# Recurrence of a hybrid decoder step: W times key and gram in one product, D one step later, four pieces of work moved within their steps

## What was changed

The tiles `tokb` (b by token) and `Rb` become one tile `bR`, so that W's two products with them become one of 128 columns in step 1, evicted by two VectorE operations in step 1; the products and the eviction of D move from step 1 to step 2. `DOUBLED` and `allocate` follow. In step 2 TensorE does `pe_first` (L1085) ahead of `pe_post`; in step 4 `pe_first` ahead of a modulation part; in step 7 four state transposes and the modulation transposes come ahead of what waits for `pair_done`. ScalarE does the tail eviction of step 6 ahead of the inverse's. VectorE does the two key products of step 1 ahead of the inverse's addition, and the rest of its preparation of step 1 ahead of the tail and post work.

```diff
@@ pe_rwkv
+            if s == 2:
+                pe_first(pe, B, a, c, d, s)
             if 0 <= c < PAIRS:
                 pe_post(pe, B, c, s)
             if s == 0:
                 pe_prep_in(pe, B, a, 1)
+            if s not in (2, 5):
+                pe_first(pe, B, a, c, d, s)
             if s == 4:
                 pe_late_vector(pe, B, it, 0)
-            if s != 5:
-                pe_first(pe, B, a, c, d, s)
...
+            if 0 <= b < PAIRS and s == 7:
+                pe_sample_states(pe, B, b)
+            if s == 7 and it <= PAIRS:
+                if c >= 0:
+                    pe.wait_ge(S("post_dve"), 3 * c + 3)
+                pe_ada_turn(pe, B, late_vector(it), B.bank[4][:, 256:512], B.adas[2])
             pe_second(pe, B, a, b, c, d, s)
...
-            if s == 7 and it <= PAIRS:
-                if c >= 0:
-                    pe.wait_ge(S("post_dve"), 3 * c + 3)
-                pe_ada_turn(pe, B, late_vector(it), B.bank[4][:, 256:512], B.adas[2])
@@ act_rwkv
+            if 0 <= d < PAIRS and s == 6:
+                act_tail(act, B, d, s)
             if 0 <= b < PAIRS:
                 act_inverse(act, B, b, s)
-            if 0 <= d < PAIRS and s == 6:
-                act_tail(act, B, d, s)
@@ dve_rwkv
+            if a < PAIRS and s == 1:
+                dve_prep_keys(dve, B, a)
             if 0 <= b < PAIRS:
                 dve_inverse(dve, B, b, s)
+            if a < PAIRS and s == 1:
+                dve_prep(dve, B, a, s)
             if 0 <= d < PAIRS and s in (0, 5):
                 dve_tail(dve, B, d, s)
...
-            if a < PAIRS:
+            if a < PAIRS and s != 1:
                 dve_prep(dve, B, a, s)
@@ pe_sample_states is new, taken out of pe_second (s == 7)
+def pe_sample_states(pe, B, b):
+
+    pe.wait_ge(B.sem("samp_ev"), 8 * (b + 1))
+    for i in range(4, DB):
+        pe.transpose(B.bank[7][0:HD, at(i % 4, 128)], B.STs[b % 2][:, i], B.ident[:])
@@ pe_post
             for h, r in TILES4:
-                pe.matmul(bank[3 + r][hs(h), at(q)], B.WU[hs(r), q, h, 0], B.tokb[x][hs(r), q, hs(h)], start=True, stop=True)
-            for h, r in TILES4:
-                pe.matmul(bank[3 + r][hs(h), at(NQ + q)], B.tokk[x][hs(r), q, hs(h)], B.tokV[x][hs(r), q, hs(h)], start=True, stop=False)
-            for h, r in TILES4:
-                mm = pe.matmul(bank[3 + r][hs(h), at(NQ + q)], B.tokb[x][hs(r), q, hs(h)], B.WU[hs(r), q, h, 1], start=False, stop=True)
+                mm = pe.matmul(bank[3 + r][hs(h), at(q, 128)], B.WU[hs(r), q, h, 0], B.bR[x][hs(r), q, h].rearrange("p k t -> p (k t)"), start=True, stop=True)
                 if q == NQ - 1:
                     mm.then_inc(S("post_mm"), 1)
     if s == 2:
         pe.wait_ge(S("post_dve"), 3 * c + 1)
-        for q, h, r in UNITS4:
-            mm = pe.matmul(bank[3 + r][hs(h), at(q)], B.WU[hs(r), q, h, 0], B.Rb[x][hs(r), h, q], start=True, stop=True)
-            if q == NQ - 1:
-                mm.then_inc(S("post_mm"), 1)
+        for q in range(NQ):
+            for h, r in TILES4:
+                pe.matmul(bank[3 + r][hs(h), at(q)], B.tokk[x][hs(r), q, hs(h)], B.tokV[x][hs(r), q, hs(h)], start=True, stop=False)
+            for h, r in TILES4:
+                mm = pe.matmul(bank[3 + r][hs(h), at(q)], B.bR[x][hs(r), q, h, 0], B.WU[hs(r), q, h, 1], start=False, stop=True)
+                if q == NQ - 1:
+                    mm.then_inc(S("post_mm"), 1)
@@ dve_post
     if s == 1:
         dve.wait_ge(S("post_mm"), 16 * c + 6)
-        dve.tensor_tensor(B.At[:].rearrange("p r q j -> p (r q) j"), B.ps[:, 3:5, 0:256].rearrange("p r (q j) -> p r q j", q=NQ),
-                          B.id64[:].unsqueeze(1).to_broadcast([128, 8, HD]), ALU.add)
+        both = B.ps[:, 3:5, :].rearrange("p r (q k t) -> p r q k t", q=NQ, k=2)
+        dve.tensor_tensor(B.At[:].rearrange("p r q j -> p (r q) j"), both[:, :, :, 0], B.id64[:].unsqueeze(1).to_broadcast([128, 8, HD]), ALU.add)
+        dve.tensor_tensor(B.RP[:], both[:, :, :, 1], B.AR[x][:, 1, 0:SEQ].rearrange("p (q r t) -> p r q t", q=NQ, r=2), ALU.add).then_inc(S("post_dve"), 1)
+    if s == 2:
+        dve.wait_ge(S("post_mm"), 16 * c + 10)
         fac = B.fac[:, c].rearrange("p (q r) -> p r q", r=2).unsqueeze(3).to_broadcast([128, 2, NQ, HD])
-        dve.tensor_tensor(B.DB[:], pair(256), fac, ALU.mult)
+        dve.tensor_tensor(B.DB[:], B.ps[:, 3:5, 0:256].rearrange("p r (q t) -> p r q t", q=NQ), fac, ALU.mult)
         dve.drain()
         dve.tensor_copy(B.STh[:, 1], B.DB[:, 0, 0]).then_inc(S("post_dve"), 1)
-    if s == 2:
-        dve.wait_ge(S("post_mm"), 16 * c + 10)
-        dve.tensor_tensor(B.RP[:], pair(0), B.AR[x][:, 1, 0:SEQ].rearrange("p (q r t) -> p r q t", q=NQ, r=2), ALU.add).then_inc(S("post_dve"), 1)
@@ dve_prep_keys is new, taken out of dve_prep (s == 1)
+def dve_prep_keys(dve, B, a):
+    P = B.p
+    dve.wait_ge(B.sem("prep_act"), 4 * a + 3)
+    dve.tensor_tensor(P["km"], P["km"], B.rkv[1][:, a, :], ALU.mult)
+    dve.scalar_tensor_tensor(out=P["ta"], in0=P["ta"], scalar=1.0, in1=P["kk"], op0=ALU.add, op1=ALU.mult)
```

More of the change, by code:

```diff
@@ L69 @@
     pass
-DOUBLED = [("AR", [2, T])] + [(n, [NQ, 128]) for n in ("tokV", "tokk", "tokb")] + [("AV", [NQ, 2, 2, HD])] + \
-    [(n, [2, NQ, CH]) for n in ("Tt", "Rb", "Rk")] + [("STs", [DB, HD])]
+DOUBLED = [("AR", [2, T])] + [(n, [NQ, 128]) for n in ("tokV", "tokk")] + [("bR", [NQ, 2, 2, HD]), ("AV", [NQ, 2, 2, HD])] + \
+    [(n, [2, NQ, CH]) for n in ("Tt", "Rk")] + [("STs", [DB, HD])]
 def allocate(nc, ctx, io):
@@ L178, in allocate @@
     second = {n: sb(st, f"{n}1", [128] + dims) for n, dims in DOUBLED}
-    B.AR, B.tokV, B.tokk, B.tokb, B.AV, B.Tt, B.Rb, B.Rk, B.STs = [[first[n], second[n]] for n, _ in DOUBLED]
+    B.AR, B.tokV, B.tokk, B.bR, B.AV, B.Tt, B.Rk, B.STs = [[first[n], second[n]] for n, _ in DOUBLED]
     B.ysq = sb(st, "ysq", [128, 9, HD])
@@ L1182, in pe_second @@
     if s == 7:
[L1183 to L1186, removed]
         if 0 <= d < PAIRS:
@@ L1303, in pe_post @@
             pe.matmul(o, B.Rk[x][p, h, q], B.tokV[x][p, q, hs(h)], start=True, stop=False)
-            mm = pe.matmul(o, B.Rb[x][p, h, q], B.WU[p, q, h, 1], start=False, stop=True)
+            mm = pe.matmul(o, B.bR[x][p, q, h, 1], B.WU[p, q, h, 1], start=False, stop=True)
             if q == NQ - 1 and h == 1:
@@ L1347, in dve_post @@
     x = c % 2
-    pair = lambda lo: B.ps[:, 3:5, lo:lo + 256].rearrange("p r (q t) -> p r q t", q=NQ)
     if s == 1:
         dve.wait_ge(S("post_mm"), 16 * c + 6)
-        dve.tensor_tensor(B.At[:].rearrange("p r q j -> p (r q) j"), B.ps[:, 3:5, 0:256].rearrange("p r (q j) -> p r q j", q=NQ),
-                          B.id64[:].unsqueeze(1).to_broadcast([128, 8, HD]), ALU.add)
+        both = B.ps[:, 3:5, :].rearrange("p r (q k t) -> p r q k t", q=NQ, k=2)
[3 more added lines that the diff above has]
+        dve.wait_ge(S("post_mm"), 16 * c + 10)
         fac = B.fac[:, c].rearrange("p (q r) -> p r q", r=2).unsqueeze(3).to_broadcast([128, 2, NQ, HD])
-        dve.tensor_tensor(B.DB[:], pair(256), fac, ALU.mult)
+        dve.tensor_tensor(B.DB[:], B.ps[:, 3:5, 0:256].rearrange("p r (q t) -> p r q t", q=NQ), fac, ALU.mult)
         dve.drain()
         dve.tensor_copy(B.STh[:, 1], B.DB[:, 0, 0]).then_inc(S("post_dve"), 1)
-    if s == 2:
-        dve.wait_ge(S("post_mm"), 16 * c + 10)
-        dve.tensor_tensor(B.RP[:], pair(0), B.AR[x][:, 1, 0:SEQ].rearrange("p (q r t) -> p r q t", q=NQ, r=2), ALU.add).then_inc(S("post_dve"), 1)
     if 3 <= s <= 6:
@@ L1400, in act_prep @@
         act.activation(by_head(B.tokk[a % 2]), turned(0), ACT.Copy)
-        act.activation(by_head(B.tokb[a % 2]), turned(1), ACT.Copy).then_inc(S("tok_ev"), 1)
+        act.activation(B.bR[a % 2][:, :, :, 0, :].rearrange("p q h i -> p h q i"), turned(1), ACT.Copy).then_inc(S("tok_ev"), 1)
     if s == 6:
@@ L1421, in dve_prep @@
     if s == 1:
-        dve.wait_ge(S("prep_act"), 4 * a + 3)
-        dve.tensor_tensor(P["km"], P["km"], k, ALU.mult)
-        dve.scalar_tensor_tensor(out=P["ta"], in0=P["ta"], scalar=1.0, in1=P["kk"], op0=ALU.add, op1=ALU.mult)
         if a >= 1:
@@ L1445, in dve_prep @@
         dve.tensor_tensor(n8(B.U), g[:, :, :, 0], m8(B.up16[:]), ALU.mult)
-        dve.tensor_tensor(n8(B.Rb[a % 2]), g[:, :, :, 1], m8(B.up2[:, 1]), ALU.mult).then_inc(S("gram_ev"), 1)
+        dve.tensor_tensor(B.bR[a % 2][:, :, :, 1, :].rearrange("p q h t -> p h q t"), g[:, :, :, 1],
+                          B.up2[:, 1].unsqueeze(1).unsqueeze(1).to_broadcast([128, 2, NQ, CH]), ALU.mult).then_inc(S("gram_ev"), 1)
     if s == 5:
```

## What the kernel has to compute

```python
def wkv7_scan(r, w, k, v, a, b, s0):
    # for each token t, with state S [value, key]:
    #   S = S * w_t + (S @ a_t) b_t^T + v_t k_t^T
    #   y_t = S @ r_t
    ...
# called with a = -kk, b = kk * a_h
```

```
A  = I + W^T b        D = fac * (k^T V + b^T U)
R' = R + W^T Rb       Y0 = Rk^T V + Rb^T U
```

## Where the time went without the edit

| | |
|---|---|
| time, median of 3 runs | 1826.52 us (1825.19 to 1829.04) |
| profiled execution | span 1824.3 us |
| TensorE matmul busy | 1708.8 us, 94%, 23793 instructions |
| VectorE busy | 652.9 us, 36%, 1688 instructions |
| ScalarE busy | 521.7 us, 29% |
| one 41.0 us round of the recurrence (436.5 to 477.5) | TensorE 37.49, VectorE 31.18, ScalarE 14.76 us busy, granted clock 1.00 |

### Its profile

The page is one execution under the profiler, slowest core; times in us unless marked ns, Lnnn a source line. Parts: engine busy times, 40 slices in busy tenths (PEclk is TensorE's granted clock), DMA queues, the critical chain, the costliest instruction groups (busy, mean ns, idle before and its releaser), DMA issues.

```text
span 1824.3 us, 53901 instructions
## 1 busy us (share of the span) xinstructions
PE 1708.8 (94%) x23793; PEld 1366.5 (75%) x23793; DVE 652.9 (36%) x1688; ACT 521.7 (29%) x1337; POOL 148.4 (8%) x219
## 2 busy tenths in 40 slices
PE   5999999999998898999999999999999989999996
PEld 3877777777776576999987764687776777999984
DVE  4341115777775333111112500313886241111114
ACT  3112213333332113111112400313998131111113
POOL 2111100000000002000000100000332002000002
PEclk8999999999999998999999999998999989999998
DMA  8665846333444588999999795355000389999944
GB/s 321 205 228 202 274 122 193 108 108 109 123 115 146 161 224 330 414 416 417 418 396 231 206 240 144 120 141 138 2 2 2 102 339 354 415 415 418 418 175 176
DMA packets 195433, 413.66 MB, mean 227 GB/s; under 512 B 53702, under 2 KB 135330, under 8 KB 186722
## 3 DMA queue, kind: packets, MB, share of 16 engines
q1 hardware_dynamic: 176434, 358.08, 57.0%
q0 software_dynamic: 11040, 39.85, 6.0%
q10 hardware_dynamic: 7760, 12.79, 1.9%
HBM read 356.97 MB, written 57.91 MB: 227 GB/s over the span
## 4 chain that ended last, share of the span: by engine, by line
PE 43%; issue 8%; ACT 5%; DVE 3%; DMA 1%; POOL 1%; DVEq 0%; another core or an unknown queue 0%; ACTq 0%; SPq 0%; POOLq 0%
PE bank L2089 12%; PE bank L2084 6%; PE bank L2102 5%; PE bank L2108 4%; PE bank L1792 3%; PE bank L3010 3%; PE bank L3157 1%; ACT region_a L3258 1%; ACT region_a L3268 1%; POOL x_slots L1913 1%; PE bank L3121 1%; PE bank L2938 1%; PE bank L2076 1%; ACT kvtok L3258 1%; PE bank L2120 1%
## 5 line engine op out<-in xcount | busy, mean ns | idle before, releaser
L2084 PE MATMUL bank<-wg,slot_x 128*32 128x384 f32 x1056 | 119.3, 492 | 1.7 <-issue 0.9
L2089 PE MATMUL bank<-wg,slot_x 128*32 128x128 f32 x1056 | 120.8, 275 | 0.0
L2089 PE MATMUL bank<-wu,slot_x 128*32 128x128 f32 x1056 | 119.6, 273 | 0.4 <-issue 0.4
L2089 PEld LDWEIGHTS bank<-wg,slot_x 128*32 128x32 f32 x1056 | 116.2, 111 | 3.0 <-issue 0.5
L2084 PE MATMUL bank<-wu,slot_x 128*32 128x384 f32 x1056 | 118.2, 488 | 0.0
L2089 PEld LDWEIGHTS bank<-wu,slot_x 128*32 128x32 f32 x1056 | 113.5, 110 | 0.9 <-issue 0.9
L649 PE MATMUL bank<-xm,wp 128*128 128x272 f32 x480 | 113.8, 395 | 0.1
L2108 PE MATMUL bank<-wd,actT 128*32 128x256 f32 (+1 forms) x640 | 107.3, 326 | 0.0
L2102 PE MATMUL bank<-wd,actT 128*32 128x384 f32 x960 | 106.7, 486 | 0.0
L649 PEld LDWEIGHTS bank<-xm,wp 128*128 128x128 f32 x480 | 90.1, 190 | 21.2 <-issue 2.7
L2550 DVE COPY actT<-bank 128x192 f32<-128x192 f32 x30 | 10.7, 358 | 225.3 <-PE bank L2120 225.3
(11 more groups left out here) (678 smaller groups left out, 3990.1 us busy)
## 6 DMA issues: line engine op xcount, KB each, us to landing
wg<-in_moe_w_gate_dram SPq DMA_DIRECT2D x22, 2048.0 KB, 17.2
wu<-in_moe_w_up_dram SPq DMA_DIRECT2D x22, 2048.0 KB, 17.4
wd<-in_moe_w_down_dram SPq DMA_DIRECT2D x22, 2048.0 KB, 17.9
xT<-in_ada_w_dram SPq DMA_DIRECT2D x40, 1024.0 KB, 5.3
w<-in_moe_w_gate_dram SPq DMA_DIRECT2D x10, 2048.0 KB, 16.9
fT<-in_moe_w_up_dram SPq DMA_DIRECT2D x10, 2048.0 KB, 16.5
gall<-in_moe_w_down_dram SPq DMA_DIRECT2D x10, 2048.0 KB, 17.6
wp<-in_rwkv_w_rkv_dram SPq DMA_DIRECT2D x24, 512.0 KB, 4.3
```

What stands on the lines that cost most here:

```text
L2084: mm = pe.matmul(ps[32 * j:32 * j + 32, 0:GW], x[:, k, 32 * j:32 * j + 32], w[:, k, 0:GW], start=k == 0, stop=k == KT - 1)
L2089: mm = pe.matmul(ps[96:128, q * 128:(q + 1) * 128], x[:, kk, 32 * q:32 * q + 32], w[:, kk, GW:FF], start=kk == 0, stop=kk == KT - 1)
```

## Forecast, written ahead of the run

TensorE, busy nearly all the recurrence at full clock, was taken as the bound, so only a shorter stream or fewer waits could win. Merge 2 + tail eviction 5 + keys 4 + modulation transposes 1 = 12 us: 1814.5 us, between 1806 and 1824.

## Measured

Change in run time: -0.58%.

The changed kernel took 1818.3 us (median of 4 runs, 1816.13 to 1821.17), beside 1827.78 us for the kernel before in the same comparison: 9.5 us less, ratio 0.9942, 95% interval 0.9923 to 0.9961.

What follows compares the result with a forecast made beforehand.

Steps and rivals of the forecast that it cites:

- The tail eviction: ScalarE's step 6, ahead of the inverse's: removes up to 1.5 us in five rounds, about 1 us each had, 5 us.
- The key products ahead: VectorE's key products ahead of the inverse's addition: L1085's wait goes, 0.6 us kept in seven rounds, 4 us.
- The merged product: TensorE: 32 issues a pair fewer, not their columns; 1.6 us become 1.1 at best, 0.3 us a pair, about 2 us.
- The modulation transposes ahead of the wait for the gated pair: TensorE, ahead of L1193: modulation transposes cover 0.2 us a round of its wait, 1 us in all.
- The strongest way to the other side: VectorE becomes the limit of steps 1 to 3, adding 2.5 us a round beyond savings, about 1834 us; slower 0.07.
- Nothing given back behind the recurrence: Stages behind the recurrence start on its last pair, so none of the 12 us is given back later.

## Looking back

### Why the prediction was right, and in which steps not

The main cause is waits removed from TensorE's stream by reordering the engines that feed it, above all ScalarE. The recurrence runs in rounds of 41 to 44 us, one turn of the loop each. A steady one fell from 43.43 to 41.66 us, by 1.77 us; TensorE's idle time in it fell from 3.51 to 1.16 us, while its busy time rose by 0.58 us. With all the reorderings and without the merged product it fell further, to 41.33 us. The forecast of 1814.5 us, 12 us less, had the direction, and the measured 1818.3 us, 9.5 us less, lies in its range of 1806 to 1824.

- **The tail eviction, said to be worth about 1 us in each of five rounds.** Right in mechanism and size. The transposed gram product (L1105) waited 1.5 us for ScalarE, which first made the inverse's eviction although the tail's input had been there for 1.3 us. With this swap alone put into the kernel before, the round fell by 1.04 us; taken alone out of the changed kernel, it rose by 1.03 us, and the next round by 1.60 us. The rest of the 1.5 us turned into a wait of 0.42 us for VectorE's masked copy, as the prediction said. This is over half of the round's gain.
- **The key products ahead, said to keep 0.6 us of a wait of 1 us, 4 us in seven rounds.** Right in mechanism, too large in size. VectorE's product that releases the row-sum product (L1085) ended 6.9 instead of 9.5 us into the round, and the wait, which had stood in six rounds, went. With this piece alone two steady rounds fell by 0.43 and 0.25 us and the whole recurrence by 1.9 us. Of what came back, 0.2 us a round shows as a wait for VectorE's chunk states; the rest isn't resolved.
- **The merged product, said to give 0.3 us a pair because columns, not issues, cost.** This is the step that failed. Together with the reorderings it costs: with all reorderings and without the merge a round takes 41.33 us, with it 41.66 us. On TensorE it saved nothing: what stands behind the products of W, D and R' starts 9.66 us into the round with the merge and 9.61 us without. On VectorE it costs. VectorE waits for TensorE once, at the end of D's products or of R' products. Without the merge the eviction of R' stood behind that wait, 0.61 us from its start to the next piece's; the merge puts D's eviction there, with the copy of 0.20 us that must follow it, 0.87 us together, and what VectorE does next begins 0.31 us later, with no gap to make it up in the steps behind. TensorE's next chunk product needs that copy and starts 0.05 us after its end, 11.00 instead of 10.78 us into the round. The prediction counted TensorE's products and never asked what the later D does to VectorE's chain. Put alone into the kernel before, the merge did shorten the round, by 0.59 us, but by the traces mostly by taking D's eviction out of the way of the same product that releases L1085: that wait fell from 1.0 to 0.27 us. Once the keys are ahead, that wait is gone already. No run moved D without the merge, so the two are told apart by the timelines alone.
- **The modulation transposes ahead of the wait for the gated pair, said to cover 0.2 us.** It fits: before, the waits there were 0.34 us in a steady round; after, none, and step 7 is 0.26 us shorter between the two traces. It was not run by itself. Nor was the move of step 4's transposes (L1093 of the kernel before) ahead of a modulation part, beside which a wait of 0.23 us went. Of the 2.10 us that all reorderings gave together, the tail eviction and the keys gave 1.47 us alone; these two moves are the likely source of the other 0.63 us, which isn't shown.
- **The strongest way to the other side, VectorE as the limit of steps 1 to 3 at 2.5 us a round.** The mechanism is there, at a fraction of the size. VectorE works almost without a gap from 10.0 to 29.9 us of a round. With 1.5 us of its work moved from step 3 into its idle time in step 0, the chunk product of step 4 came 0.47 us sooner and the round fell by 0.28 us, so this cap costs some tenths and not microseconds. (The 64 products of D, which the prediction calls gram products there, are k^T V and b^T U.)
- **Nothing given back behind the recurrence.** In the two profiles something was: from the last eviction of W and U to the end the changed kernel took 2.0 us longer. Its granted clock was 0.83 in the first 10 us of that stretch, against 1.00 before, which I estimate from these two at 1.7 us of the full clock's work. With the tail eviction late again the clock in that stretch was 1.00, so it is not the same in every kernel with the merge; whether the change brings it about isn't shown.

The run times give a gain between 7.1 and 14.1 us, so they don't tell 12 from 9.5 us. In the traces the recurrence gained 8.1 us where the forecast had all of its 12: the tail eviction put in alone gave 4.4 of 5 us and the keys alone 1.9 of 4, and the merge took away instead of giving 2. Beside this, the first two full rounds after the tail begins gained only 0.23 and 0.51 us, against 1.77 and 1.79 us in the next two. In the first two TensorE has idle time that no wait explains (0.7 us, 0.6 us and 0.5 us, once each), and 0.3 us for modulation weights. In other kernels such gaps fell elsewhere: with all reorderings and no merge one round took 46.06 us beside neighbours of 42.00 and 41.33. In it TensorE stood still for 1.9 us, and then the granted clock was 0.50, its lower level of 1.2 GHz, from 425 to 431 us; over the 20 us from 420 to 440 it was 0.83. That execution took 1824.04 us, the other three of the same kernel 1815.95 to 1818.44, which speaks for the execution and not the code. What brings such gaps about was not settled.

### What to carry to other kernels

When an engine's stream waits for an eviction, look at what the evicting engine did just before: where the input of the eviction that is waited for had been there (1.3 us here), the order within the step is gain at no cost, and here it added to the others (1.04 us put in alone, 1.03 us taken out alone). A merge of two products is to be priced on the engine that empties them, not on the one that computes them: ask which eviction and which dependent copy now stand behind the last wait of the most packed engine. Two changes that remove the same wait don't add, so try each alone and both together. And a short wait can hide in the busy time of an engine whose instructions overlap: compare when the same instruction starts, counted from the start of the round, rather than idle sums alone.

### What the runs showed of the hardware

Products of 64x64 blocks in float32 that use all four quarters of the array follow one another fast: 96 of 64 columns took 1.71 us from start to the next piece's start (18 ns each), 32 of 128 columns 0.93 us in the gram product (29 ns each) and 1.19 us in the merged one (37 ns each). Where W and U are made, on the two diagonal quarters only, 32 of 128 columns took 1.89 us (59 ns each). The Trainium skill, page "TensorE: Matmul & The Clock Gate", section "Part 3: Packing small matmuls — row/col tiling", says that products at different tile positions of the array run concurrently; the trace agrees: products of the same 128 columns started 29 ns apart on four quarters and 59 ns apart on two.

VectorE's copy of 64 columns (D's, L1368) took 0.20 us and its addition of 512 columns (L1467) 0.69 us, both reading SBUF: an eighth of the columns for over a quarter of the time. The Trainium skill, page "VectorE: DVE Perf Modes", section "The TRN2 errata", tells of a fixed extra cost for each VectorE instruction that reads SBUF; the two durations agree with one. So D's small copy weighs in the chain: with it D's eviction takes 0.87 us until the next piece starts, R' alone 0.61 us.

TensorE's clock fell where it had stood still. With all reorderings and no merge the granted clock was 1.00 up to a gap of 1.9 us at 422 to 424 us, and 0.50 from 425 to 431 us, although TensorE was then busy without a break.
